# Two MLP stages: the last two groups of hidden tiles summed in the same eight PSUM banks, and the second MLP's doubled modulation sums placed in four groups

### Which function is being tuned?

```python
# x: 512 tokens x 1024; D_FF = 4096; first_block, for layer l in (0, 1)
mod = (cond @ ada_w[l] + ada_b[l])          # 6 x 1024 modulation values
h = rms_norm(x, norm_mlp_g[l]) * (1.0 + scale_f) + shift_f
x = x + gate_f * (jnp.square(jax.nn.relu(h @ w_mlp_up[l])) @ w_mlp_down[l])
# second_block, later
mod_lat = (s_c @ w_ada[l] + b_ada[l])       # condition of the latents
mod_ctx = s_cc @ w_ada[l] + b_ada[l]        # condition of the context, same weights
```

### Which lines change?

In both MLPs the down products of groups 6 and 7 go to the same eight banks and are added to x once. Those of group 6 run with the hidden tile outermost (tile j into all eight banks), and each finished tile releases ScalarE and VectorE to make tile j's parts of group 7; then tile 0 of group 7 goes to all banks, and then tiles 1 to 3, one bank after the other. In the second MLP the 16 weight tiles with two sums are every other tile of the first four groups instead of all tiles of the first two. The context matmul that follows has one more wait.

```diff
@@ gpsimd
-            with pool.Fori(0, 48 // slots) as g:
-                for j in range(slots):
-                    pool.wait_ge(side_used, g * slots + (j + 1))
-                    pool.dma_start(side_tile(j), side_source(side.first + g * slots + j)).then_inc(side.here[j], 16)
+            if SPREAD:
+                with pool.Fori(0, SPREAD) as g:
+                    for m in range(KB):
+                        pool.wait_ge(side_used, g * KB + (m + 1))
+                        pool.dma_start(side_tile(m % slots), side_source(side.first + g * (KB // 2) + (
+                            m // 2 + m % 2 * KB * BOTH))).then_inc(side.here[m % slots], 16)
+            with pool.Fori(SPREAD, 6) as g:
...
@@ side_sums
+            conds = side.conds[:2 if spread and m % 2 == 0 else 1]
             for c, cond in enumerate(conds):
...
@@ TensorE, new
+        def last_bank(m):
+
+            return (4, 5, 6, 7, 0, 1, 3, 2)[m]
+
+        def last_downs(pe):
+
+            def part(j, m, n, start=False, stop=False):
+                a, b = PASSES[n]
+                return pe.matmul(bank(M.ps, last_bank(m)), E.v[:, a, j, m * P:(m + 1) * P], E.coef[:, b, j],
+                                 start=start, stop=stop)
+
+            pe.wait_ge(v_ready, (GROUPS - 2) * G + G)
+            pe.wait_ge(coef_ready, (GROUPS - 2) * G + 2 * G)
+            pe.wait_ge(activated, (GROUPS - 1) * G + 2 * G)
+            for j in range(G):
+                for m in range(KB):
+                    if j == 0:
+                        pe.wait_ge(added, (GROUPS - 2) * KB + min(m + 1, 4))
+                    for n in range(3):
+                        last = part(j, m, n, start=j + n == 0)
+                last.then_inc(part_done, 1)
+            pe.wait_ge(v_ready, (GROUPS - 1) * G + 1)
+            pe.wait_ge(coef_ready, (GROUPS - 1) * G + G + 1)
+            for m in range(KB):
+                for n in range(3):
+                    part(0, m, n)
+            pe.wait_ge(v_ready, (GROUPS - 1) * G + G)
+            pe.wait_ge(coef_ready, (GROUPS - 1) * G + 2 * G)
+            for m in range(KB):
+                for j in range(1, G):
+                    for n in range(3):
+                        last = part(j, m, n, stop=j == G - 1 and n == 2)
+                last.then_inc(v_done, 1)
...
-            with pe.Fori(0, GROUPS - 1) as g:
+            with pe.Fori(0, GROUPS - 2) as g:
                 ups(pe, g + 1)
                 downs(pe, g)
-            downs(pe, GROUPS - 1)
+            ups(pe, GROUPS - 1)
+            last_downs(pe)
...
@@ ScalarE
             activations(GROUPS - 1, False)
-            high_coef(GROUPS - 1)
+            act.wait_ge(v_here, (GROUPS - 1) * 16 + 16)
             for j in range(G):
+                act.wait_ge(part_done, j + 1)
+                act.wait_ge(scaled, (GROUPS - 1) * G + (j + 1))
+                step(act.copy(E.coef[:, HI, j], E.act[:, j]))
+                act.sem_inc(coef_high, 1)
                 high_v(j)
...
@@ VectorE
-            with dve.Fori(0, BOTH) as g:
+            if SPREAD:
+                with dve.Fori(0, SPREAD) as g:
+                    low_coef(g)
+                    scales(g + 1, True, g)
+                    adds(g, True)
+                    step.again()
+            with dve.Fori(SPREAD, GROUPS - 2) as g:
                 low_coef(g)
                 scales(g + 1, True, g)
-                adds(g, side.conds)
+                adds(g, False)
                 step.again()
...
             low_coef(GROUPS - 2)
             scales(GROUPS - 1, False, GROUPS - 2)
-            adds(GROUPS - 2)
+            for j in range(G):
+                low_coef(GROUPS - 1, j, j + 1)
+                low_v(GROUPS - 1, j)
             if next_cols is not None:
                 layer_params(dve, step, M, lambda name: M.cols[:, COLS[name][0]:sum(COLS[name])], 1)
-            low_coef(GROUPS - 1)
-            for j in range(G):
-                low_v(GROUPS - 1, j)
-            adds(GROUPS - 1)
+            adds(GROUPS - 2, bank_of=last_bank)
```

More of the change, by code:

```diff
@@ L1134, in gated_mlp_stage @@
     BOTH = 2
+    SPREAD = 2 * BOTH if len(side.conds) > 1 else 0
     with stage(nc, *[f"u_here{j}" for j in range(G)],
                "v_here", "u_high", "u_ready", "v_high", "v_ready", "u_done", "activated",
-               "scaled", "coef_high", "coef_ready", "v_done", "added", "act_done", "dve_done",
+               "scaled", "coef_high", "coef_ready", "v_done", "part_done", "added", "act_done", "dve_done",
                "side_used", "sq_made", "sq_added", "ctx_here", "ctx_made", "ctx_added", "root", "h_scaled", "h_plain",
@@ L1141, in gated_mlp_stage @@
         (v_here, u_high, u_ready, v_high, v_ready, u_done, activated, scaled,
-         coef_high, coef_ready, v_done, added, act_done, dve_done, side_used, sq_made, sq_added, ctx_here, ctx_made, ctx_added,
+         coef_high, coef_ready, v_done, part_done, added, act_done, dve_done, side_used, sq_made, sq_added, ctx_here, ctx_made, ctx_added,
          root, h_scaled, h_plain, h_high, h_ready, cols_used, cols_here) = s[G:]
@@ L1207, in _, with side_sums @@
             pool.sem_inc(side_used, slots)
-            with pool.Fori(0, 48 // slots) as g:
-                for j in range(slots):
-                    pool.wait_ge(side_used, g * slots + (j + 1))
-                    pool.dma_start(side_tile(j), side_source(side.first + g * slots + j)).then_inc(side.here[j], 16)
+            if SPREAD:
[6 more added lines that the diff above has]
+                for m in range(KB):
+                    pool.wait_ge(side_used, g * KB + (m + 1))
+                    pool.dma_start(side_tile(m % slots), side_source(side.first + g * KB + m)).then_inc(
+                        side.here[m % slots], 16)
             add_squares(pool, squares, total, sq_made, sq_added)
-        def side_sums(dve, step, g, m, conds):
+        def side_sums(dve, step, g, m, spread):
             slots = side.slots
@@ L1227, in side_sums @@
             dve.sem_inc(side_used, 1)
-            if m == KB - 1:
-                for c in range(len(conds)):
-                    step(dve.tensor_copy(side.out[:, bass.ds(g * KB, KB), c], side.sums[:, c, :]))
+            if m == KB - 1 and not spread:
+                step(dve.tensor_copy(side.out[:, bass.ds(g * KB, KB), 0], side.sums[:, 0, :]))
+            elif m == KB - 1:
+                for c in range(2):
+                    step(dve.tensor_copy(side.out[:, bass.ds(g * (KB // 2), KB // 2), c], side.sums[:, c, 0:KB:2]))
+                step(dve.tensor_copy(side.out[:, bass.ds(g * (KB // 2) + BOTH * KB, KB // 2), 0], side.sums[:, 0, 1:KB:2]))
         def first_ups(pe):
@@ L1267, in _ @@
             first_ups(pe)
-            with pe.Fori(0, GROUPS - 1) as g:
+            with pe.Fori(0, GROUPS - 2) as g:
                 ups(pe, g + 1)
                 downs(pe, g)
-            downs(pe, GROUPS - 1)
+            ups(pe, GROUPS - 1)
+            last_downs(pe)
             if ctx is not None:
                 pe.wait_ge(ctx_added, KB)
+                pe.wait_ge(added, 4 + (GROUPS - 2) * KB + 5)
                 pe.matmul(M.ps[:, CTX:2 * CTX], M.ones[:, :], E.ctx_sum[:, :], start=True, stop=True)
@@ L1339, in _ @@
             activations(GROUPS - 1, False)
-            high_coef(GROUPS - 1)
+            act.wait_ge(v_here, (GROUPS - 1) * 16 + 16)
             for j in range(G):
+                act.wait_ge(part_done, j + 1)
+                act.wait_ge(scaled, (GROUPS - 1) * G + (j + 1))
+                step(act.copy(E.coef[:, HI, j], E.act[:, j]))
+                act.sem_inc(coef_high, 1)
                 high_v(j)
             for m in range(KB):
-                act.wait_ge(added, 4 + (GROUPS - 1) * KB + m + 1)
+                act.wait_ge(added, 4 + (GROUPS - 2) * KB + m + 1)
                 if m == 0:
@@ L1364, in low_u, with low_coef @@
                 dve.sem_inc(u_ready, 1)
-            def low_coef(g):
-                for j in range(G):
+            def low_coef(g, first=0, end=G):
+                for j in range(first, end):
                     dve.wait_ge(coef_high, g * G + (j + 1))
@@ L1387, in scales, with adds @@
                         low_u(g + 1, j + SLOTS - G)
-            def adds(g, conds=()):
+            def adds(g, spread=None, bank_of=lambda m: 4 + m % 4):
                 for m in range(KB):
                     dve.wait_ge(v_done, g * KB + (KB + m + 1))
-                    step(dve.scalar_tensor_tensor(M.x[:, m], bank(M.ps, 4 + m % 4), M.mod[:, 5 * KB + m, 0:1], M.x[:, m],
+                    step(dve.scalar_tensor_tensor(M.x[:, m], bank(M.ps, bank_of(m)), M.mod[:, 5 * KB + m, 0:1], M.x[:, m],
                                                   ALU.mult, ALU.add))
                     dve.sem_inc(added, 1)
-                    if conds:
-                        side_sums(dve, step, g, m, conds)
+                    if spread is not None:
+                        side_sums(dve, step, g, m, spread)
```

### What does the profiler show before the change?

The page is one execution under the profiler, slowest core; times in us unless marked ns, Lnnn a source line. Parts: engine busy times, 40 slices in busy tenths (PEclk is TensorE's granted clock), DMA queues, the critical chain, the costliest instruction groups (busy, mean ns, idle before and its releaser), DMA issues. The chain is left out here.

```text
span 4118.3 us, 50129 instructions
## 1 busy us (share of the span) xinstructions
PE 3655.4 (89%) x17647; PEld 3038.4 (74%) x17647; DVE 2632.1 (64%) x5013; ACT 1553.7 (38%) x2760; POOL 607.0 (15%) x508
## 2 busy tenths in 40 slices
PE   3887899999888888998997988987887999999998
PEld 2656787788766677777785845667887888888887
DVE  6766424577666653247775655559996767777777
ACT  3344434332234443433223433432286333333332
POOL 2100000101030000011011200043300223322222
PEclk8999999999999999999998988999998999999999
DMA  6332122355221112224451200022346788888887
GB/s 245 108 96 67 35 77 82 114 192 207 79 82 42 54 31 67 72 86 160 175 202 64 75 6 6 12 95 90 94 177 261 279 306 294 314 294 302 298 307 267
DMA packets 180822, 598.68 MB, mean 145 GB/s; under 512 B 18944, under 2 KB 55552, under 8 KB 177280
## 3 DMA queue, kind: packets, MB, share of 16 engines
q1 hardware_dynamic: 129488, 409.78, 28.1%
q0 software_dynamic: 51120, 186.14, 12.9%
HBM read 559.15 MB, written 36.70 MB: 145 GB/s over the span
## 5 line engine op out<-in xcount | busy, mean ns | idle before, releaser
L389 PE MATMUL ps<-mix_w,mix_h 128*128 128x384 f32 (+1 forms) x2304 | 537.1, 383 | 55.7 <-DVE mix_h L1103 22.7
L3189 PE MATMUL ps<-peer_v,peer_coef 128*128 128x512 f32 x2304 | 544.7, 392 | 26.8 <-DVE peer_coef L3304 15.8
L389 PEld LDWEIGHTS ps<-mix_w,mix_h 128*128 128x128 f32 x2304 | 424.7, 196 | 160.7 <-issue 51.0
L3189 PEld LDWEIGHTS ps<-peer_v,peer_coef 128*128 128x128 f32 x2304 | 431.9, 188 | 116.9 <-issue 16.0
L3178 PE MATMUL ps<-peer_h,peer_u 128*128 128x384 f32 x2208 | 401.1, 336 | 3.7 <-PEq L102 3.7
L3178 PEld LDWEIGHTS ps<-peer_h,peer_u 128*128 128x128 f32 x2208 | 389.0, 188 | 10.9 <-issue 4.0
L1259 PE MATMUL ps<-mlp_coef,mlp_v 128*128 128x512 f32 x1536 | 354.0, 391 | 24.4 <-DVEq L1375 24.4
L1259 PEld LDWEIGHTS ps<-mlp_coef,mlp_v 128*128 128x128 f32 x1536 | 290.3, 189 | 85.7 <-DVEq L1375 25.3
L1248 PE MATMUL ps<-mix_h,mlp_u 128*128 128x512 f32 x1344 | 310.6, 392 | 18.3 <-DVEq L1364 18.3
L1248 PEld LDWEIGHTS ps<-mix_h,mlp_u 128*128 128x128 f32 x1344 | 253.9, 189 | 72.7 <-DVEq L1364 19.5
L823 DVE TENSOR_TENSOR mix_w<-mix_raw,mix_w 128x1024 fp32r<-128x1024 f32 (+1 forms) x136 | 153.3, 1143 | 238.7 <-ACT mix_w L612 238.7
(11 more groups left out here) (553 smaller groups left out, 6551.7 us busy)
## 6 DMA issues: line engine op xcount, KB each, us to landing
peer_raw_v<-in_v_tiles SPq DMA_DIRECT2D x128, 512.0 KB, 10.2
peer_raw_u<-in_u_tiles SPq DMA_DIRECT2D x104, 512.0 KB, 11.6
mlp_tiles<-in_w_ada POOLq DMA_DIRECT2D x96, 512.0 KB, 4.6
mix_raw<-in_w_rest SPq DMA_DIRECT2D x68, 512.0 KB, 3.6
mlp_raw_v<-in_w_down SPq DMA_DIRECT2D x16, 2048.0 KB, 8.1
mlp_raw_u<-in_w_up SPq DMA_DIRECT2D x56, 512.0 KB, 9.3
mix_raw<-in_w_a SPq DMA_DIRECT2D x48, 512.0 KB, 3.7
expert_weights<-peer_table SPq DMA_DIRECT2D x6, 4096.0 KB, 12.3
```

Source lines behind the costliest of these rows:

```text
L389: last = pe.matmul(proj(u, n_cols), M.H[:, x, k, b * P:(b + 1) * P], V.w[:, y, i % SLOTS_W, k % 2 * n_cols:(k % 2 + 1) * n_cols], start=k ...
L3189: last = pe.matmul(bank(M.ps, 2 * b + half), Q.coef[:, x, t % 4, b * P:(b + 1) * P], Q.v[:, y, t % 4, half * BANK:(half + 1) * BANK], star ...
```

### How fast was the old version?

| | us |
|---|---|
| median of 3 executions (lowest, highest) | 4124.31 (4115.85, 4124.42) |
| the profiled execution, its span | 4120.0, 4118.3 |
| TensorE, VectorE, ScalarE busy | 3655.4, 2632.1, 1553.7 |
| downs(1) and ups(3) of the second MLP, window 1957.00 to 2011.30: TensorE, VectorE busy | 45.25, 41.43 of 54.30 |
| downs(2) and ups(4), window 2011.30 to 2054.90: TensorE, VectorE busy | 43.60, 31.39 of 43.60 |
| granted TensorE clock, 1939 to 1940, 1940 to 1941, 1941 to 1942 us | 1.00, 0.83, 0.50 |

### Did it help?

Faster: a run takes 0.63% less time than it did.

| | before | after |
|---|---|---|
| median of 5 executions, us | 4124.31 | 4094.28 |
| lowest to highest, us | 4115.85 to 4126.84 | 4087.84 to 4098.90 |
| profiled execution, span, us | 4118.3 | 4097.2 |

The ratio after to before is 0.9937, 95% interval 0.9922 to 0.9951: 20 to 32 us less. The profiled execution of after, 4098.84 us, was nearly the slowest of its five.

The account below looks back on a forecast made before the run. The prediction took TensorE to bound both MLPs, idle only where it waits for VectorE. Gains of 14.6 and 10.3 us at the ends and 2 us from the spread sums made 27 us off 4124.3, 4097 us, range 4087 to 4107.

Parts of the forecast that it names:

- The ends: Last two groups of each MLP: both waits and the slow clock behind them go, 14.6 us and 10.3 us net.
- The preparation of the last group is hidden tile by tile: Group 6 to 7: casts and subtractions end about 3.5 us after the last tile, covered by 5.4 us of matmuls.
- The shorter waits of the spread sums: Second MLP's doubled sums: waits of about 9.2 us in two groups shrink to about 4.5 us in four.
- Most of the shorter waits may end before it falls: Second MLP's spread sums: clock falls some 5.4 us after TensorE stops, so most waits of about 4.5 us may escape it.
- gain of the spread: Second MLP, doubled sums over four groups instead of two: put at 2 us.
- the clock term: Spread sums' short waits: most may end before the clock falls; where it falls, about 1.4 us are lost again.
- the spread term: Second MLP's doubled sums over four groups: shorter waits, less some slow clock, gain 2 us.
- The total: Whole kernel: 27 us off 4124.3, to 4097 us; chance of faster 0.95.

### Why was the prediction right in its total and wrong in one term?

The main cause of the gain is that TensorE no longer waits, at the ends of the two MLPs, for the high and low parts of the last group's coefficients and down weights. From the last up products to the end of the sum of squares the first MLP takes 68.5 us instead of 83.1 and the second 68.5 instead of 78.8, 25.0 us in all; with the ends changed and the doubled sums left as they were, both are 68.5 us too, and the kernel takes 0.9937 of the time before (0.992 to 0.9953).

- *The ends, forecast 14.6 and 10.3 us: right.* Measured 14.65 and 10.33 us. The forecast added the waits (14.3 and 10.1 us), the slow matmuls behind them (1.7 and 1.5 us), and took off 1.35 us for a new wait on the last relu and a later sum of squares. The new wait is 0.94 us, and the last matmul of the sum of squares comes 0.27 us later behind the last down product.
- *The preparation of the last group is hidden tile by tile: right.* The forecast gave it 3.5 us after the last tile, and 3.1 us were measured, under 5.4 us of matmuls. When all four tiles were released only at the end of the group before, waits of 3.28 and 0.86 us came back in the second MLP and both ends together grew by 11.1 us. The other 14 us do not hang on the release tile by tile. By the rows they come from two reorderings that the kernel with the late release kept: TensorE starts the last group with its tile 0, which was ready 3.28 us after it had stopped, where before it waited 14.30 and 10.11 us for all four tiles; and in the first MLP 24 small instructions for the next layer, 4.5 us of VectorE, no longer stand ahead of the low parts. The forecast took both waits away whole and did not name the second reordering, which by the rows is why the first MLP's wait was 4.2 us longer than the second's. No run separates the two.
- *The shorter waits of the spread sums (the 16 doubled sums over four groups instead of two), forecast four of 4.5 us: right.* Measured 4.53, 4.45, 4.45 and 4.30 us.
- *"Most of the shorter waits may end before it falls" (the granted TensorE clock, from 2.4 to 1.2 GHz), gain of the spread 2 us: wrong.* This is the step that failed. It took the 5.4 us after which the clock fell behind one long wait (5.3 by windows of 0.5 us) for a delay that holds each time. In the same trace the clock fell 2.1 us after the matmuls had stopped at the second long wait (1989.8 to about 1991.9 us), and 3.9 and 2.7 us after at the ends of the two MLPs; the forecast used none of these. Behind the short waits it fell each time, after 4.6, 2.4, 3.1 and 3.5 us of idle time, and the slow phase then lay on 3.4, 4.8, 5.5 and 6.0 us of running matmuls. They lost 9.7 us over four waits, against 3.1 us over two long ones. The stretch from the second MLP's first down products to its last up products grew from 261.2 to 267.5 us, by 6.3 us. With the spread sums alone it was 268.0 us and the kernel took 1.001 of the time before (0.9998 to 1.0023). With 18 matmuls without use in each short wait the clock stayed at 2.4 GHz, the 48 matmuls behind each took 11.2 us instead of 12.8 to 14.0, and the stretch fell to 258.4 us, 2.8 us below the kernel before; so it is the clock term alone that turned a gain of about the forecast size into a loss. How much of the 6.3 us is the spread's own is less sure: with two long waits and the ends changed the matmuls behind them were 5.2 us too slow and the stretch was 263.6 us in two profiles, against which the spread costs 4 us. The times of whole kernels do not show either number: the whole change and the ends alone, timed on one chip, took 4098.14 and 4093.24 us as medians and 4095.7 us both as means.
- *The total, forecast 27 us: measured 30.0 us in the medians, 20 to 32 by the interval, and 23.7 us when the change was timed again beside the kernel before (4098.14 against 4121.81, ratio 0.9944, 0.9931 to 0.9958, that is 17 to 28 us).* The terms that are shown sum to 18.6 us, just outside the first interval and inside the second. The missed 8 us of the spread term were made up by time outside the two MLPs' stretches, which differs from execution to execution: 3692.7 and 3680.3 us in two profiles of the same changed kernel. So the closeness of the total is partly luck. Most of these 12 us are slower matmuls: TensorE was busy 3660.3 us in one and 3651.6 us in the other with the same 17647 matmuls, at a mean granted clock of 0.953 and 0.956. Why the clock differs between executions stays open.

The Trainium skill, page "TensorE: Matmul & The Clock Gate", section "HAM oscillation — how this bites in real kernels", describes a kernel in which a wait in each pass slows the clock anew, so that the cost of the transition is paid in every pass instead of once. The traces here agree that each wait is paid for: the same 18 us of waiting cost 9.7 us of slow matmuls in four pieces, and in two pieces 3.1 us before and 5.2 us with the ends changed.

### What carries over to other kernels?

Where a pipeline ends in two groups that share single buffers, sum both into separate accumulators with the shared operand outermost in the first: each operand is free after a part of the group, and its successor is prepared under the rest. Do not split a wait of TensorE into several shorter ones for its own sake: count each one's slow matmuls behind it as well (1.5 to 3.0 us here), and read from several waits of the trace, not from one, when the clock falls. Shift work off the late engine until the wait is gone, or give TensorE something to run in it: that took 9.1 us off the stretch here, though the kernel's median (4092.69 us) does not set it clearly apart from the others. Before crediting a wait's end to one idea, look at what else ran ahead of it on the late engine: 4.5 us of it were small instructions that only had to go later.

### What did the runs show of the hardware that was not expected?

A stop of TensorE cost about as much behind it whether it was short or long. Behind stops of 4.3 to 4.6 us, 48 matmuls of 128x512 took 12.8 to 14.1 us instead of 11.04; behind stops of 9.1 to 9.6 us they took 12.5 and 12.7 us in the kernel before, and 13.9 and 13.4 us in two profiles with the ends alone. That is 1.7 to 3.0 us for a short stop and 1.5 to 2.8 us for a long one, so two stops in place of one about double the loss. The idle time before the clock fell was not fixed: 5.3 and 2.1 us in the two long waits of one profile, 2.4 to 4.6 us in the short ones. Within one kernel the values repeat closely: 12.78, 13.41, 13.72, 13.99 us in one profile of the whole change and 12.76, 13.65, 13.89, 14.05 in another. Why the long waits were followed by 12.51 and 12.71 us in the kernel before, and by 13.88 and 13.36 us with the ends alone, where the second MLP's program is the same up to there, stays open. Eighteen matmuls whose result nobody reads, 4.24 us of them, were enough to hold the clock at 1.00 through each of the four waits of 4.3 to 4.5 us.
